# Items of a mixture-of-experts layer run in TensorE tiles of one form

### What does this kernel compute?

```python
def expert_step(acc, p):
    w1e, w3e, w2e, c = p
    h = jax.nn.silu(x2d @ w1e) * (x2d @ w3e)
    return acc + c[:, None] * (h @ w2e), None

out, _ = lax.scan(expert_step, jnp.zeros_like(x2d), (w1, w3, w2, combine.T))
```

### Which lines change?

The transposes in an item (one for the activations, two for the gathered tokens) become four products each: 32 columns of the source are the weights, the identity is what moves. The third token tile is selected with all 128 rows instead of 16. For that its other rows are cleared again on GpSimd after the convolution, ScalarE waits for the clearing before it writes the third tile, and the fetch of the expert outputs into that tile waits until the last selection is over.

```diff
+            pool.wait_ge(sem("conv_done"), NC_ - DVE_CHUNKS)
+            pool.memset(tok[:, 2, :], 0.0).then_inc(sem("tok_zero"), 1)
...
+                    if j == 2:
+                        pool.wait_ge(sem(f"xg_ready{l}"), n + 2)
+                        pool.sem_inc(sem("all_selected"), 1)
                     for c in range(2):
...
-                    rows = min(P, TOKENS[l] - j * P)
                     for q in range(QUARTERS):
-                        last = pe.matmul(ps[SLOTS * q:SLOTS * (q + 1), 2, 0:256], pick[0:rows, j, :],
-                                         tok[0:rows, j, q * 256:(q + 1) * 256], start=(j == 0), stop=(j == TILES[l] - 1),
+                        last = pe.matmul(ps[SLOTS * q:SLOTS * (q + 1), 2, 0:256], pick[:, j, :],
+                                         tok[:, j, q * 256:(q + 1) * 256], start=(j == 0), stop=(j == TILES[l] - 1),
                                          skip_group_check=True)
...
+            def turn_by_quarters(dst, src):
+
+                for q in range(QUARTERS):
+                    r = slice(SLOTS * q, SLOTS * (q + 1))
+                    last = pe.matmul(dst[r, :], src[:, r], ident, start=True, stop=True, skip_group_check=True)
+                return last
...
-                    last = pe.transpose(ps[:, 3, m * P:(m + 1) * P], xg[:, m * P:(m + 1) * P], ident)
+                    last = turn_by_quarters(ps[:, 3, m * P:(m + 1) * P], xg[:, m * P:(m + 1) * P])
...
-                pe.transpose(ps[:, 4, 0:P], hs, ident).then_inc(sem(f"h_turned{l}"), 1)
+                turn_by_quarters(ps[:, 4, 0:P], hs).then_inc(sem(f"h_turned{l}"), 1)
...
+                    if j == 2:
+                        act.wait_ge(sem("tok_zero"), 2)
```

### Where does the old version spend its time?

How to read it: one execution, slowest core, us unless ns; L and a number is a source line. 1 busy time by engine, 2 the same in 40 slices (tenths; PEclk the granted TensorE clock), 3 DMA queues, 4 the chain that set the end, 5 groups by cost and what they waited for, 6 DMA issues and landing times.

```text
span 743.9 us, 18845 instructions
## 1 busy us (share of the span) xinstructions
PE 676.8 (91%) x7535; PEld 418.3 (56%) x7536; DVE 297.1 (40%) x933; ACT 206.2 (28%) x546; POOL 18.3 (2%) x22
## 2 busy tenths in 40 slices
PE   6999799979999999995599999999998999999985
PEld 5888457754555555552237747856554555555551
DVE  0799752256221212111054402777248312212226
ACT  1552342052222212220042101477511222222211
POOL 0000000020000000000200000000000000000001
PEclk9999899989999999998799999999997999999998
DMA  9999430512799899999999900000109975935944
GB/s 294 359 390 384 123 124 30 209 64 81 286 385 401 306 402 353 359 334 350 356 378 387 331 0 1 1 1 1 58 0 364 393 293 200 403 135 209 405 172 166
DMA packets 87246, 176.42 MB, mean 237 GB/s; under 512 B 7824, under 2 KB 21881, under 8 KB 87209
## 3 DMA queue, kind: packets, MB, share of 16 engines
q1 hardware_dynamic: 73200, 158.41, 58.2%
q0 software_dynamic: 2528, 9.57, 3.5%
q10 hardware_dynamic: 11481, 7.94, 3.5%
HBM read 164.11 MB, written 11.80 MB: 236 GB/s over the span
## 4 chain that ended last, share of the span: by engine, by line
PE 64%; DMA 22%; DVE 6%; ACTq 2%; ACT 2%; issue 2%; POOL 1%; SPq 0%; DVEq 0%; POOLq 0%
DMA ring<-in_moe_w 20%; PE ps L755 12%; PE ps L550 7%; PE ps L769 7%; PE ps L729 5%; PE ps L673 4%; PE ps L903 4%; PE ps L879 4%; PE ps L970 3%; PE ps L645 2%; PE ps L656 2%; PE ps L817 2%; PE ps L938 1%; DMA ring<-in_conv_w_pw 1%; PE ps L576 1%
## 5 line engine op out<-in xcount | busy, mean ns | idle before, releaser
L755 PE MATMUL ps<-ring,work 128*32 128x256 f32 x2816 | 164.5, 386 | 21.4 <-DMA ring<-in_moe_w 15.0
L755 PEld LDWEIGHTS ps<-ring,work 128*32 128x32 f32 x2816 | 95.0, 111 | 84.1 <-issue 29.6
L1063 ACT ACTIVATE work<-ps 128x256 f32<-128x256 f32 (+6 forms) x148 | 53.3, 374 | 227.3 <-PE ps L769 84.4
L1667 DVE TENSOR_TENSOR work<-work,ps 128x128 f32<-128x128 f32 x44 | 12.7, 288 | 226.7 <-ACT work L1186 206.0
L769 PE MATMUL ps<-ring,work 128*32 128x256 f32 x1408 | 85.5, 382 | 7.5 <-DVE work L1669 3.8
L729 PE MATMUL ps<-tok,work 128*32 128x256 f32 (+1 forms) x968 | 65.9, 387 | 0.5 <-issue 0.3
L1400 DVE SCALAR_TENSOR_TENSOR work<-work,wdw 128x272 f32<-128x272 f32 x150 | 65.1, 498 | 1.0
L769 PEld LDWEIGHTS ps<-ring,work 128*32 128x32 f32 x1408 | 41.0, 109 | 41.3 <-DVE work L1669 17.0
L550 PE MATMUL ps<-xT,ring 128*128 128x272 f32 x256 | 60.8, 401 | 1.6 <-DMA ring<-in_conv_w_pw 1.6
L550 PEld LDWEIGHTS ps<-xT,ring 128*128 128x128 f32 x256 | 49.6, 194 | 12.0 <-issue 1.6
L729 PEld LDWEIGHTS ps<-tok,work 128*32 128x32 f32 (+1 forms) x968 | 29.7, 110 | 29.7 <-issue 13.2
(11 more groups left out here) (273 smaller groups left out, 715.5 us busy)
## 6 DMA issues: line engine op xcount, KB each, us to landing
ring<-in_moe_w SPq DMA_DIRECT2D x120, 1024.0 KB, 12.2
ring<-in_conv_w_pw SPq DMA_DIRECT2D x12, 1024.0 KB, 12.2
ybuf<-work ACTq DMA_DIRECT2D x42, 128.0 KB
ybuf<-const POOLq DMA_DIRECT2D x2, 2560.0 KB, 11.8
ring<-in_kv_w_k SPq DMA_DIRECT2D x4, 1024.0 KB, 14.2
ring<-in_kv_w_v SPq DMA_DIRECT2D x4, 1024.0 KB, 10.9
ring<-in_attn_w_q SPq DMA_DIRECT2D x4, 1024.0 KB, 10.8
ring<-in_attn_w_o SPq DMA_DIRECT2D x4, 1024.0 KB, 10.8
```

The costliest lines, as they stand in the source:

```text
L755: last = pe.matmul(h_halves[SLOTS * q:SLOTS * (q + 1)], xTg[:, k, :], w13[:, :, k, q * P:(q + 1) * P], start=(k == 0), stop=(k == NC_ - 1) ...
L1063: return act.activation(dst, src, ACT.Copy)
```

### What were the times without the change?

| what | us |
|---|---|
| median of 3 runs (lowest, highest) | 747.51 (744.68, 750.06) |
| the profiled execution: its time, its span | 745.72, 743.9 |
| PE busy, PEld busy | 676.8, 418.3 |
| DVE busy, ACT busy, POOL busy | 297.1, 206.2, 18.3 |
| products with w1 and w3 (L755), busy | 164.5 |
| products with w2 (L769), busy | 85.5 |
| gather (L729), busy | 65.9 |
| transposes L739, L762, busy | 18.2, 14.1 |

### What was predicted before the run?

In each mixture TensorE sets the pace first, then weight transfers. First mixture saves 3.6 us over ten items plus 0.4 at the last, second loses about 1.1: net about 3 us saved, 744.5 us, range 739 to 749.5.

### Faster or slower?

New time over old: 1.0062, so slower.

| | before | after |
|---|---|---|
| median of 12 runs, us (lowest, highest) | 746.55 (744.55, 750.06) | 751.94 (747.21, 754.70) |
| ratio of after to before, estimated from all runs (not the quotient of the medians) | | 1.0062 (95%: 1.0040 to 1.0085) |
| span of the profiled execution, us | 743.9 | 747.9 |

A forecast was written before the change was run, and what follows sets the result against it.

The forecast's parts named there:

- First step: First mixture's items: without the tile-form wait, 0.36 us saved per item, 3.6 us over ten, and 0.4 us at the last.
- the 0.51: First mixture, gather before the turn: with one tile form the gather's loads end near 310.42, 0.51 us earlier.
- Second step: First mixture, eleven items paced by TensorE: time saved per item starts the weight transfers earlier, so it reaches the end.
- Third step: Second mixture: the drain hides behind the activation and the longer turn costs 0.15 us; fourteen items lose about 1.1 us.
- The 0.07 us: Second mixture, turn of the activations: at most 0.07 us per item comes back from the drain no longer needed.
- Fourth step: Third tile's second clearing and the later fetch of its rows: off the chain, so no time was counted for them.
- The rival named: An item's 24 quarter records issue at 57 ns, next product 0.6 us later in fourteen items; about 757 us; over 1% slower: 0.10.

### Why was the prediction wrong?

The forecast was 744.5 us, 3 us faster; the kernel takes 751.94, slower by 0.62% (0.40 to 0.85).

**The main cause** is the turn by quarters, which adds to the wait from the gated activations to the product with w2 (an item is the work on 32 token slots of one expert). VectorE copies the turned activations only when the last of the turn's eight records is done (a record is one entry of the profile; each of the four products shows as two): 0.51 us after the first load in the second mixture, where one transpose took 0.36. The item there goes from 6.90 to 7.03 us, and the second mixture, from its first product to its last, from 142.0 to 143.8. With the quarters in the second mixture alone the kernel took 1.0039 of the time before (1.0018 to 1.0059); with those turns put back to whole transposes the ratio of the whole change fell from 1.0062 to 1.0026; with the quarters in the second mixture alone and its activations turned twice over it was 1.0104. The two mixtures add up: 0.39% with the quarters in the second alone, 0.26% with the whole change in the first alone, 0.62% with both.

**First step, 0.36 us saved per item of the first mixture: too large.** The forecast took the turn to begin 0.51 us earlier, and to be 0.15 us longer. The waits for a change of tile form did go: the loads of the turn begin 1.30 us after the first load of the gather instead of 1.75. The term that was mis-sized is the 0.51, which was read off the loads. Without the wait the loads run ahead of their products, so from the gather's first product to the turn's first product it is 1.30 us instead of 1.55, and only 0.25 us is saved. The turn itself, from its first product to VectorE's copy, takes 0.47 us instead of 0.36, 0.11 longer and so near the forecast. What was left of 0.25 is 0.14 us per item (7.46 to 7.32), and the 128-row third tile with whole transposes has as much (7.33), so the quarters won nothing on top of it. The Trainium skill, page TensorEngine Tiling (Array Packing), section Tiling Modes, says that switching the tiling mode drains TensorE. The trace agrees: 0.41 us of idle in the weight loads at each change of tile form, none where the form stayed and no other wait held.

**Second step, time saved in the first mixture "reaches the end": this failed.** The chain of waits passes from TensorE to the weights' transfers at 256 us, and I concluded that an earlier hand-over moves the rest. The transfers did start 1.8 us earlier, and the last item started 0.9 us later. With the third tile left out, items were 0.56 us shorter than before and the hand-over came at 204.87 us instead of 256.76, yet the last item started 190.6 us after the mixture's first product, against 189.6. The transfers nearly filled that stretch in parallel with TensorE: over the 190 us from the mixture's first product they had the DMA engines busy at a share of 0.95 before, and 0.96 with the third tile left out, at 345 and 344 GB/s. Where a stall was filled (248 to 260 us, a share of 0.74 before), the rate in the 40 us behind it sank from 379 to 333 GB/s (one profile each). The gain had nowhere to go. Why the rate sank is not shown.

**A part I did not look for: the first mixture got longer.** In the three kernels that turn by quarters in it, its last item takes 8.7 us, in the five others 6.9 to 7.6, and it starts 190.8 to 191.8 us after the first product instead of 189.6 to 190.6. The longer item is one at the lower clock: after the change the granted clock is 0.50 (1.2 GHz) for its products with w1 and w3 and for its gather, 3.64 and 2.52 us, after TensorE had waited 4.32 us for weights; with whole transposes and the 128-row tile the same two take 3.35 and 1.29. In the five others the clock is already low in the 32 records ahead of the last wait for weights (3.30 to 3.64 us), where it only shortens that wait (2.87 to 3.17 us); with the quarters these ran at full clock (1.93 us), the wait was longer (4.25 to 4.32), and the low clock fell on the last item. So the low stretch moved from where it was hidden to where it counts. That this goes with the quarters is shown by eight profiles, what ties them is not, and the prediction had no term for it. With the whole change in the first mixture alone the cost is 0.26% (0.02 to 0.49), so this part may be anything from almost nothing to as much as the second mixture's. The profiles of before and after show 2.4 us lost in the first mixture and 1.8 in the second.

**Third step, the second mixture loses about 1.1 us: right in kind, too small.** The forecast was fourteen items at 0.15 us for the longer turn, less 0.07 given back. The drain was indeed hidden behind the activations, and the turn was longer by the 0.15 us forecast. The 0.07 us is the term that was mis-sized: TensorE takes up the turn 0.12 us after the activations are ready, before 0.13, so an item loses 0.13 us and fourteen lose 1.8. In the profiles the fifteenth item begins 98.9 us after the mixture's first product instead of 96.7 (one turn was a further 0.33 us slower), and the mixture as a whole is 1.8 us longer, so behind the fourteenth item nothing more was lost. There the kernel before waited for weights at the end, and the slower one does not: its chain stays on TensorE to the last product. The runs with the quarters in this mixture alone say 0.39%, about 2.9 us (1.3 to 4.4).

**Fourth step, the second clearing and the later fetch lie off the chain: right as far as the runs tell.** The kernel with only these and the 128-row tile took 747.00 us against 747.01, ratio 1.0009 (0.9985 to 1.0032).

**The rival named, that an item's 24 short records follow each other at the 57 ns of the wide ones, for 757 us:** its side was right and its mechanism was not. Twenty-four records take 0.86 us and one 0.274, so they follow each other at (0.86 - 0.274) / 23 = 25 ns; eight more took 0.22 us, 28 ns each. The records are not slow, but there are eight of them ahead of VectorE's copy where the transpose was one. By the 28 ns, an estimate, a turn of four records instead of eight would reach the copy in about 0.40 us, against 0.36 with the transpose. So most of the added wait would come from the second record of each product, which a transpose does not have, and not from cutting in four; no run here separates the two.

### What carries over to other kernels?

Before a product is cut into pieces to spare a change of tile form, look at who waits for its last piece: if the next engine does, the pieces lengthen the chain even when they stream well, and the drain that they spare may already lie behind another wait. Count records and not products: one transpose was one record here, and its four quarters were eight. Read a saving off the products and not off the weight loads, which can run ahead of them. A chain of waits that passes from an engine to transfers does not say that the transfers would end earlier if they were let go earlier; look at their share of the time ahead of the hand-over, or leave work out of the engine's stretch and see whether the end moves. Where two stages use the same code, ask in each which wait ends last.

### What did the runs show of the hardware?

Records of 128 columns in the four column quarters follow each other at 25 to 28 ns (24 of them in 0.86 us, one taking 0.274; eight more took 0.22 us). The Trainium skill, page TensorE: Matmul & The Clock Gate, section Wait — 56ns, not 53.3ns?, says that start-to-start never drops below about 25 ns however few the columns. The trace does not go below it, but it does not show a floor either: records of 256 columns in the same quarters follow each other at 57 ns, so the 25 to 28 ns go with the width.

A granted clock of 0.50 cost nothing while the engine had to wait for weights behind the slowed work (32 records in 3.64 us, then 2.89 us of waiting, before the change), and cost time where the work followed the wait (3.64 us and 2.52 us in the last item after the change).

Transfers let go earlier did not keep their rate: with the stall at 248 to 260 us filled (the DMA engines' share there rose from 0.74 to 1.02), the next 40 us brought 333 GB/s instead of 379, at a share of 0.97 against 1.03. So a busy share near 1 stood for quite different rates.
